# Four gated stages of width 2816: seven half-sized products per pair of weight tiles, for nine of eleven pairs

**Profile.** The page is one execution under the profiler, slowest core; times in us unless marked ns, Lnnn a source line. Parts: engine busy times, 40 slices in busy tenths (PEclk is TensorE's granted clock), DMA queues, the critical chain, the costliest instruction groups (busy, mean ns, idle before and its releaser), DMA issues. The chain is left out here.

```text
span 3569.7 us, 55179 instructions
## 1 busy us (share of the span) xinstructions
PE 3509.4 (98%) x21495; PEld 3065.6 (86%) x21495; DVE 1857.6 (52%) x2761; ACT 1283.9 (36%) x1890; POOL 111.0 (3%) x138
## 2 busy tenths in 40 slices
PE   9999999999999999999999999999999999999998
PEld 7888888888888888787888888999999988799987
DVE  3333763335333555565743336556765267866653
ACT  3232442223222333333332325455433244543332
POOL 1000210001000010000010000000000000000001
PEclk9999999999999999999999999999999999999999
DMA  4233222232323322222222322221222321112232
GB/s 140 94 104 103 84 89 94 94 101 97 94 97 98 110 83 73 76 77 77 83 83 94 102 99 72 72 71 60 89 94 95 101 68 46 42 66 97 92 101 77
DMA packets 89579, 311.06 MB, mean 87 GB/s; under 512 B 10801, under 2 KB 15281, under 8 KB 89297
## 3 DMA queue, kind: packets, MB, share of 16 engines
q1 hardware_dynamic: 89056, 307.19, 26.1%
q0 software_dynamic: 368, 1.68, 0.2%
HBM read 306.73 MB, written 2.10 MB: 87 GB/s over the span
## 5 line engine op out<-in xcount | busy, mean ns | idle before, releaser
L672 PE MATMUL ps<-x_hi,w_hi 128*128 128x512 f32 (+2 forms) x3776 | 1287.3, 341 | 5.5 <-DVE w_lo L1952 1.4
L672 PE MATMUL ps<-x_hi,w_lo 128*128 128x512 f32 (+2 forms) x3776 | 1277.9, 338 | 0.0
L672 PE MATMUL ps<-x_lo,w_hi 128*128 128x512 f32 (+2 forms) x3776 | 1273.6, 337 | 0.0
L1952 DVE TENSOR_TENSOR w_lo<-raw,w_hi 128x1024 fp32r<-128x1024 f32 x577 | 702.4, 1226 | 361.0 <-ACT w_hi L1314 348.9
L672 PEld LDWEIGHTS ps<-x_hi,w_hi 128*128 128x128 f32 x3776 | 710.8, 188 | 109.7 <-issue 18.3
L672 PEld LDWEIGHTS ps<-x_hi,w_lo 128*128 128x128 f32 x3776 | 711.6, 188 | 79.3
L672 PEld LDWEIGHTS ps<-x_lo,w_hi 128*128 128x128 f32 x3776 | 710.2, 188 | 79.1
L1314 ACT ACTIVATE w_hi<-raw 128x1024 fp32r<-128x1024 f32 x577 | 601.7, 1052 | 108.2 <-PE ps L672 100.6
L672 PE MATMUL ps<-h_hi,w_hi 128*128 128x512 f32 (+3 forms) x1824 | 618.8, 339 | 4.4 <-ACT f_qk L1883 1.4
L672 PE MATMUL ps<-h_hi,w_lo 128*128 128x512 f32 (+3 forms) x1824 | 608.0, 333 | 0.0
L672 PE MATMUL ps<-h_lo,w_hi 128*128 128x512 f32 (+3 forms) x1824 | 605.5, 332 | 0.0
(11 more groups left out here) (259 smaller groups left out, 2942.1 us busy)
## 6 DMA issues: line engine op xcount, KB each, us to landing
raw<-wstream SPq DMA_DIRECT2D x577, 512.0 KB, 3.4
res<-xT SPq DMA_DIRECT2D x8, 256.0 KB, 7.3
out<-res SPq DMA_DIRECT2D x8, 256.0 KB, 2.1
bias<-consts POOLq DMA_DIRECT2D x1, 1024.0 KB, 6.0
g_chunk<-consts POOLq DMA_DIRECT2D x1, 264.0 KB, 3.0
g_keep<-consts POOLq DMA_DIRECT2D x1, 256.0 KB, 3.1
par<-params SPq DMA_DIRECT2D x1, 232.5 KB, 7.7
ident<-consts SPq DMA_DIRECT2D x1, 64.0 KB, 6.4
```

What stands on the lines that cost most here:

```text
L672: m = pe.matmul(ps[:, bank, 0:n], w[:, slot, wt, :], x[:, k, c0:c0 + n], start=first and q == 0, stop=last and q == 2)
L1952: dve.tensor_tensor(w_lo[:, slot], raw[:, slot], w_hi[:, slot].bitcast(F32), ALU.subtract)\
```

**Old kernel.**

| what | value |
| --- | --- |
| time, median of 3 | 3570.2 us (3568.3 to 3572.35) |
| span of the profiled execution | 3569.7 us |
| TensorE matmul busy | 3509.4 us, 98% |
| TensorE weight load busy | 3065.6 us, 86% |
| VectorE busy | 1857.6 us, 52% |
| ScalarE busy | 1283.9 us, 36% |
| granted TensorE clock | 0.9 or more of full speed in each of 40 slices |
| HBM traffic | 87 GB/s over the span |
| first gated stage, 40 to 270 us: TensorE, VectorE, ScalarE busy | 230.00, 76.29, 65.29 us |

**Task.**

```python
D_MODEL, SEQ, DEPTH, D_FF = 1024, 512, 2, 2816

def _swiglu(x, w_gate, w_up, w_down):
    return (jax.nn.silu(x @ w_gate) * (x @ w_up)) @ w_down

def first_block(x, ...):
    for i in range(DEPTH):
        h = _swiglu(x, ffn1_w_gate[i], ffn1_w_up[i], ffn1_w_down[i])
        x = _layer_norm(ALPHA * x + MACARON_WEIGHT * h, ln_gain[i, 0], ln_bias[i, 0])
        ...  # pooling mixer or dilated attention, and a layer norm
        h = _swiglu(x, ffn2_w_gate[i], ffn2_w_up[i], ffn2_w_down[i])
        x = _layer_norm(ALPHA * x + MACARON_WEIGHT * h, ln_gain[i, 2], ln_bias[i, 2])
    return x
```

**Patch.** For nine of the eleven pairs of output tiles of both matrices (all but the first and the last pair) a *pack* of two units (two tiles of gate, or two of up) is made as a 2x2 block product: halves of the 1024 input features, two output tiles, halves of the tokens. Seven block products, each four feature blocks by three matmuls of 256 columns, stand in place of eight. The combined activations (`t_f`, four arrays of 128x1024, then split into `t_hi`, `t_lo`) are made once per stage by `combine`; the combined weights (`m_sum`) once per pack on VectorE, and three and a half units' worth of weights are split per pack in place of two: `high` on ScalarE and `low` on VectorE write step 0 (the first raw unit), steps 1 and 2 (two combined blocks each) and step 3 (half a unit), each as soon as its ring slot's product of the pack before is done. ScalarE copies partial products out of PSUM in the middle of an accumulation (`snap`), VectorE adds others to them (`add`). Gate tiles are collected in `pair`, up tiles in `h_f`, which lies where `h_lo` lies; the products stay there unsplit, and `convert` splits the nine pairs after the last pack, while TensorE works on the last four plain units. The weight stream has the units of these pairs in the order gate, gate, up, up. GpSimd's scaling of the residual now waits for the combined activations.

```diff
+HALF = S // 2
+KH = KD // 2
+QUADS = KF // 2 - 2
+PACKS = 2 * QUADS
...
+            def pack(st, i, up):
+                m, u = pack_of(st, i, up), st["u0"] + 4 * i + 2 * up
+                first = isinstance(i, int) and i == 1
+                p, q, r = pack_banks(up)
+                b = quad_of(st, i)
+                done = st["t0"] + 2 + 2 * up
+                def product(bank, step, half, src, k0, c, start, stop):
+                    slot, hi, lo = pack_slot(st, step), *src
+                    for k in range(KH):
+                        for n, (w, x) in enumerate(((w_hi, hi), (w_lo, hi), (w_hi, lo))):
+                            mm = pe.matmul(ps[:, bank, 0:HALF], w[:, slot, KH * half + k, :], x[:, k0 + k, c],
+                                           start=start and k == 0 and n == 0, stop=stop and k == KH - 1 and n == 2,
+                                           skip_group_check=True)
+                    return mm
+                def combined(c):
+                    return t_hi[:, c], t_lo[:, c]
+                every = slice(0, HALF)
+                pe.wait_ge(s_lo, u + 1)
+                if first:
+                    pe.wait_ge(s_evac, done)
+                elif up:
+                    pe.wait_ge(M["mul"], 3 * b - 1)
+                else:
+                    pe.wait_ge(M["silu"], 3 * b - 1)
+                product(p, 0, 0, x_src, 0, tokens(0), True, True).then_inc(M["prod"], 1)
+                if not first:
+                    pe.wait_ge(M["add"], 3 * m - 5)
+                product(r, 0, 1, x_src, KH, tokens(0), True, True).then_inc(M["prod"], 1)
+                pe.wait_ge(M["lo"], 2 * m + 1)
+                pe.wait_ge(M["snap"], 3 * m + 1)
+                if first:
+                    pe.wait_ge(M["tlo"], 4 * st["r0"] + 2)
+                product(p, 1, 0, combined(1), 0, every, False, True).then_inc(M["prod"], 1)
+                if not first:
+                    pe.wait_ge(M["add"], 3 * m - 3)
+                product(q, 1, 1, combined(0), 0, every, True, True).then_inc(M["prod"], 1)
+                pe.wait_ge(M["lo"], 2 * m + 2)
+                pe.wait_ge(M["snap"], 3 * m + 2)
+                if first:
+                    pe.wait_ge(M["tlo"], 4 * st["r0"] + 3)
+                product(p, 2, 0, combined(2), 0, every, False, True).then_inc(M["prod"], 1)
+                pe.wait_ge(M["snap"], 3 * m + 3)
+                product(q, 2, 1, x_src, KH, tokens(1), False, True).then_inc(M["prod"], 1)
+                pe.wait_ge(s_lo, u + 2)
+                pe.wait_ge(M["add"], 3 * m + 2)
+                if first:
+                    pe.wait_ge(M["tlo"], 4 * st["r0"] + 4)
+                product(p, 3, 0, combined(3), 0, every, False, True).then_inc(s_unit, 2)
...
+                def packs(i):
+                    for up in range(2):
+                        pack(st, i, up)
+                packs(1)
+                with pe.Fori(2, KF // 2 - 2) as i:
+                    packs(i)
...
+                def packs(i):
+                    b = quad_of(st, i)
+                    start = isinstance(i, int) and i == 1
+                    for up in range(2):
+                        m = pack_of(st, i, up)
+                        p, q, r = pack_banks(up)
+                        def out(n, half):
+                            if up:
+                                return flat(h_f[:, bass.ds(2 * i + n, 1), tokens(half)])
+                            return pair[:, n, tokens(half)]
+                        def snap(order, bank, n, half):
+                            act.wait_ge(M["prod"], 6 * m + order)
+                            act.activation(out(n, half), ps[:, bank, 0:HALF], ACT.Copy).then_inc(M["snap"], 1)
+                        if not up:
+                            if start:
+                                act.wait_ge(s_hlo, st["h0"] + 1)
+                            else:
+                                act.wait_ge(M["mul"], 3 * (b - 1) + 1)
+                        snap(1, p, 0, 0)
+                        high(i, up + 1, 0)
+                        snap(3, p, 0, 1)
+                        if not up:
+                            if start:
+                                act.wait_ge(s_hlo, st["h0"] + 2)
+                            else:
+                                act.wait_ge(M["mul"], 3 * (b - 1) + 3)
+                        snap(4, q, 1, 1)
+                        high(i, up + 1, 1)
+                        high(i, up + 1, 2)
+                        if not up:
+                            act.wait_ge(M["add"], 3 * m + 3)
+                            act.activation(pair[:, 0, META:T], pair[:, 0, META:T], ACT.Silu).then_inc(M["silu"], 1)
+                        high(i, up + 1, 3)
+                        if not up:
+                            act.wait_ge(s_unit, st["u0"] + 4 * i + 2)
+                            act.activation(pair[:, 1, tokens(0)], ps[:, p, 0:HALF], ACT.Silu, scale=-1.0)\
+                                .then_inc(M["silu"], 1)
+                            act.activation(pair[:, 1, tokens(1)], pair[:, 1, tokens(1)], ACT.Silu, scale=-1.0)\
+                                .then_inc(M["silu"], 1)
...
+                def combine():
+                    bias = st["bias"]
+                    t = 4 * st["r0"]
+                    def offset(k):
+                        return 0.0 if bias is None else par_of(bias, k)
+                    a, b = slice(0, KH), slice(KH, KD)
+                    if bias is None:
+                        dve.wait_ge(s_xhi, 2 * KD)
+                    else:
+                        dve.wait_ge(s_nrm, 2 * KD * (before_n(st) + 1))
+                    dve.tensor_tensor(t_f[:, 0], res[:, a, tokens(0)], res[:, a, tokens(1)], ALU.subtract)\
+                        .then_inc(M["t"], 1)
+                    dve.wait_ge(M["t"], t + 1)
+                    for k in range(KH):
+                        x = dve.scalar_tensor_tensor(out=t_f[:, 1, k], in0=t_f[:, 0, k], scalar=offset(KH + k),
+                                                     in1=res[:, KH + k, tokens(1)], op0=ALU.add, op1=ALU.add)
+                    x.then_inc(M["t"], 1)
+                    dve.wait_ge(M["t"], t + 2)
+                    for c, k0 in ((2, 0), (3, KH)):
+                        for k in range(KH):
+                            x = dve.scalar_tensor_tensor(out=t_f[:, c, k], in0=t_f[:, 1, k], scalar=offset(k0 + k),
+                                                         in1=res[:, k0 + k, tokens(0)], op0=ALU.subtract,
+                                                         op1=ALU.subtract)
+                        x.then_inc(M["t"], 1)
...
+                def sums_13(i, up):
+                    i, up = after(i, up)
+                    if none(i):
+                        return
+                    u = st["u0"] + 4 * i + 2 * up
+                    s = pack_slot(st, 2 * up)
+                    load_of(u, s)
+                    load_of(u + 1, s + 1)
+                    past(dve, M["lo"], 2 * pack_of(st, i, up))
+                    dve.tensor_tensor(made[:, 0:4:3], blocks[:, 2 * s:2 * s + 4:3],
+                                      blocks[:, 2 * s + 2:2 * s + 3].to_broadcast([P, 2, KH * P]), ALU.add)\
+                        .then_inc(M["sum"], 1)
...
+                    dve.tensor_tensor(made[:, 2], made[:, 3], blocks[:, 2 * pack_slot(st, 2 * up)], ALU.add)\
+                        .then_inc(M["sum"], 1)
...
+                    dve.tensor_tensor(made[:, 1], made[:, 2], blocks[:, 2 * pack_slot(st, 2 * up) + 1], ALU.add)\
+                        .then_inc(M["sum"], 1)
...
+                def packs(i):
+                    b = quad_of(st, i)
+                    for up in range(2):
+                        m = pack_of(st, i, up)
+                        p, q, r = pack_banks(up)
+                        def tile(n, c):
+                            return flat(h_f[:, bass.ds(2 * i + n, 1), c])
+                        def add(order, snap, bank, n, half):
+                            x = tile(n, tokens(half)) if up else pair[:, n, tokens(half)]
+                            dve.wait_ge(M["prod"], 6 * m + order)
+                            dve.wait_ge(M["snap"], 3 * m + snap)
+                            dve.tensor_tensor(x, ps[:, bank, 0:HALF], x, ALU.add).then_inc(M["add"], 1)
+                        sums_13(i, up + 1)
+                        add(2, 1, r, 0, 0)
+                        sum_2(i, up + 1)
+                        sum_4(i, up + 1)
+                        low(i, up + 1, 0)
+                        add(5, 3, p, 1, 1)
+                        low(i, up + 1, 1)
+                        add(6, 2, q, 0, 1)
+                        if up:
+                            dve.wait_ge(M["add"], 3 * m + 3)
+                            dve.wait_ge(M["silu"], 3 * b + 1)
+                            h = tile(0, slice(META, T))
+                            dve.tensor_tensor(h, pair[:, 0, META:T], h, ALU.mult).then_inc(M["mul"], 1)
```

(198 more changed lines are left out.)

85 lines of the change are left out of this document (82 added, 3 removed).

**Effect.** New time over old: 0.9873, so faster.

The change made the kernel faster: 3524.65 us (median of 4 runs, 3523.55 to 3525.53) against 3570.25 us (3568.3 to 3572.35), a ratio of 0.9873 with a 95% interval of 0.9859 to 0.9887. That is 45.6 us, 1.3%. The profiled executions differ by 47.0 us in span.

The account below looks back on a forecast made before the run. Matmul issue on TensorE alone was taken to set the pace of the gated stages. The terms, 3570 - 85 + 18 + 12, gave 3515 us; the stated forecast was 3513 us, range 3488 to 3550.

Parts of the forecast that it names:

- 72 packs gain 85 us: Gated stages: 84 short matmuls take 9.9 us, saving 1.2 us for each of 72 packs, some 85 us on the path.
- stalls it by 0.25 us a pack, 18 us: Inside the packs: VectorE 90% full, in an order tied to TensorE's products; stalls and extra waits cost 18 us in all.
- The lag of one microsecond: A pack's last product wants the second add, made as late as product 5; about 1 us of VectorE lag stalls TensorE.
- The openings stall TensorE by 3 us a stage, 12 us in all: Stage openings: about 11 us of activation work and 2.6 of weight sums on VectorE, mostly in idle time; 12 us stall.
- The deferred splits of the hidden tiles: End of the gated stages: 11 us of splits fit behind the last four units of 22 us.

**Why the prediction was right, and which of its terms were not.**

Main cause: the kernel got 45.6 us faster because TensorE, which alone sets the pace of the gated stages, issues seven half-sized block products in place of eight. A pair of tiles went from 11.09 to 9.92 us, 72 times, 84 us. With the second product of every pack issued twice, so that there are eight again, and all else of the change left as it is, the kernel took 3626.2 us, 101.5 us more than with seven and 56 us more than before. About half of the 84 us, 42, was given back at the stages' openings, the stretch between a stage's first four units and its first pack, where TensorE waits for VectorE's new work.

The prediction was 3513 us with a range of 3488 to 3550 (its terms add up to 3515; the other 2 us have no reason given); the kernel took 3524.65 us. Point by point:

- *A pack takes 84 matmuls at 0.1175 us, 9.9 us in place of 11.09, and 72 packs gain 85 us.* Right: 9.92 us and 84 us. The short matmuls kept their rate, 0.118 us each, although every one loads new weights and VectorE and ScalarE work beside them.
- *VectorE, 90% full and tied to TensorE's products, stalls it by 0.25 us a pack, 18 us.* Mis-sized: 0. In the steady packs the trace has TensorE busy 140.00 of 140 us and VectorE 84%. VectorE waited for TensorE ahead of its additions, 34 times in the 36 gate packs and 68 times in the 36 up packs, by up to 1.9 us, so it had caught up in nearly every pack. The lag of one microsecond that would stall TensorE at the last product did not arise there, so whether it would is not shown.
- *The openings stall TensorE by 3 us a stage, 12 us in all.* Mis-sized, and this is the step that failed: the waits were 11.1 us in each of three stages and 1.4 us in the first, 35 us in all. The work itself had been counted well (11 us of combinations and splits and 2.6 of weight sums; measured 11.0 and 3.1). What was wrong was the room. It was taken from the first stage's 12.18 us of idle VectorE, and the later stages were called "less beside the normalisation" without reading one. In them VectorE ends its last `x_lo` (the low part of the stage's input) only 5 us before TensorE ends its first four units, and then has 16 us to do: the 11.0 and 3.1, and 2 us for a multiply and the first weight split, which the prediction did not count. That makes the 11.1 us. With the combined activations and their splits cut to one column in those three stages, the waits fell from 33.6 to 7.7 us and the kernel took 3498.2 us.
- *Nothing on the clock.* Missing: after 11 us without work TensorE ran at half clock (1.2 GHz) for another 3.6 to 5.9 us, 7 us lost in the three stages. Yet with TensorE kept busy through the wait by matmuls whose result nobody reads and the clock at 1.00, the kernel gained only 3 us (3521.4 us), as TensorE then waited for a copy of ScalarE that stands behind VectorE's queue.
- *Nothing on GpSimd.* Missing: its residual scaling, which now starts after the combination, runs just beside the opening and stretches VectorE's sums from 1.22 to 1.41 us. With the scaling moved behind the second pack's splits the kernel took 3519.7 us, 4.9 us less, and by the traces 4.2 us less.
- *The deferred splits of the hidden tiles fit behind the last four units.* Right: TensorE makes those four units in 22.4 us without a wait.

That the total came within 12 us is partly luck. The allowance of 18 us for the packs was 18 too much, that of 12 us for the openings 30 too little (42, with the low clock), and the first hid most of the second. The sum by the measured parts is 3570 - 84 + 35 + 7 = 3528 us, or 3525 us with the plain pair at 11.13 us, as the trace before has it over forty units.

What is not settled: how much of the openings' loss a better order gives back. Moving 2.4 us of VectorE's splits behind the first two weight splits cut the first wait by 2.46 us, but brought a second one, and the kernel gained nothing (3527.8 us). An order that also brings forward what ScalarE's copy waits for was not tried.

**What to carry to other kernels.**

Where TensorE sets the pace and other engines have room, fewer matmul columns turn into time nearly one for one, here with VectorE 84% busy (how much fuller it could be was not tried). The once-per-stage preparation of such a scheme is dearer than its share of work suggests: read the room for it at each stage's own opening, from the last input's arrival to the bottleneck's next need, and not at the first stage, which has the most. Follow the in-order queues of both helper engines up to each thing that the bottleneck waits for; work moved out of one such chain may land in the next.

**What the runs showed of the hardware that was not expected.**

- The granted clock after waits of different length, as rows only. Waits of 0.26 and 1.16 us, 4 us apart, left the granted clock at 1.00; three of 2.5 us (with the combinations cut) were followed by a low stretch each, in the second stage a mean of 0.68 over 4 us of unbroken matmuls; one of 3.58 us (with half of the activations' splits made later) by a stretch at 0.50 that began 1 us after it; and the three of 11.1 us by 5.9, 3.6 and 5.6 us at 0.50 from the first matmul on.
- GpSimd's tensor operations on 256 columns stretch VectorE's operations that read two operands from SBUF, 1.22 to 1.41 us and 0.69 to 0.85; those on 512 columns, in the first stage, stretched a 1.22 us sum to 1.63. Not every such operation grows: two splits of 1.22 us at 495.56 and 496.71 us kept their time though GpSimd was at work. VectorE's operations with one operand in PSUM kept theirs (0.67 us). The Trainium skill, "GPSIMD Engine Reference", section "Key points", says that GpSimd shares its SBUF interfaces with VectorE and contends with instructions of two SBUF inputs; the trace agrees.
- Matmuls of these split float32 operands, each with its own weight load, start 0.231 us apart at 512 columns and 0.118 at 256. The Trainium skill, "TensorE: Matmul & The Clock Gate", section "Back-to-back issue gap", gives N / 2.4 + 2.5 ns for an isolated gap, by which these would be 216 and 109 ns; the measured ones are 7 to 8% longer, by the same share at both sizes, which is why halving the columns cost only 2%.
